# One step of a hybrid decoder: key scores on four column groups of TensorE, value pages on POOL's queue, a norm in token halves

## The chip, the cores and the metric

The kernel runs on one core of a Trainium2 chip. The metric is device time of one execution in microseconds, the median of several runs. A core has TensorE (PE in the profile; its weight loads are PEld), VectorE (DVE), ScalarE (ACT), GpSimd (POOL) and SyncE (SP), each with its own instruction queue. DMAs are issued from the queues of SP, ACT and POOL. PE's results go to PSUM, which has eight banks of 128 x 512 words. All data here is f32, and a matmul call of the kernel becomes two instructions in the trace, a transpose one.

## What is computed

One inference step for 512 new prompt tokens and 8 sequences of 4 new tokens, which have 1024 cached tokens each in pages of 128. Layer 0 is a convolution module and a mixture of experts, layer 1 differential attention with shared keys and values and a mixture of experts. The parts that the change touches, cut from the reference:

```python
def layernorm(x, g, b):
    mu = jnp.mean(xf, axis=-1, keepdims=True)
    xc = xf - mu
    y = xc * lax.rsqrt(jnp.mean(xc * xc, axis=-1, keepdims=True) + EPS)
    return y * g + b
# conv_module: GLU, depthwise conv of width 31, then
    h = jax.nn.silu(layernorm(conv, ln_g, ln_b))
    return h @ w_pw2 + b_pw2
# diff_scores_values, for prompt and sampled tokens:
    s = jnp.einsum('bqhcd,bkhcd->bhcqk', q, k) * (HEAD_DIM ** -0.5)
    s = jnp.where(dist >= 0, s - slopes * dist, NEG)
    p = jax.nn.softmax(s, axis=-1)
    a = p[:, :, 0] - lam * p[:, :, 1]
    return jnp.einsum('bhqk,bkhe->bqhe', a, v)
```

## The kernel before, in words

The kernel writes out each engine's queue by hand; semaphores that count finished pieces order the engines (`sem`, `at`).

**The convolution's norm** (lines 1740 to 1790 on PE, 1833 to 1842 on ACT, 1931 to 1942 on DVE). Channels lie on partitions in 8 tiles of 544 tokens, so the mean over channels is a matmul with a constant matrix (`all_tokens`, line 1180, two matmuls of 272 tokens per tile). After the last mean DVE centres the 8 tiles (line 1934), ACT squares them (1836), PE sums the squares, DVE adds epsilon (1936), ACT takes the root (1838), DVE the reciprocal of all 544 tokens (1938) and scales the tiles (1941), and ACT's SiLU (1841) makes the input of the second pointwise product (`pw2_rows`, line 1137), which PE starts with the first tile.

**The attention** first makes keys, values and queries. Then PE works in 33 units (`unit`, lines 483 to 507). A unit turns two key pages of a pair of sequences (`page_turned`, 465 to 473: eight transposes a page into banks 0 and 1, which DVE at line 890 and ACT at line 703 copy out as `kp`) and scores the two pages of the unit before (`page_scores`, 475 to 481). There the queries of one sequence, all 8 heads x 2 maps x 4 tokens, are the 64 columns of a stationary tile that is zero outside one head, the two sequences take two halves of PE's columns, and the 8 heads add up in PSUM:

```python
for h in heads:
    for j in range(2):
        mm = pe.matmul(ps[4 + p // 4][64 * j:64 * j + 64, c0:c0 + 128], qdec[:, 2 * pair + j, h, :], kp[n % 2][j][:, h, :], start=(h == 0), stop=(h == NH - 1))
```

Beside the first 24 units (48 pages, `PROMPT_PAGES`) PE does the prompt's attention, two items (a head and 128 queries) in three half-units: scores (line 430), which DVE biases and reduces (773), ACT's exponentials (644), DVE's weights (786 to 789), PE's turn of the weights (446) and product with the values (455). After eight units the four sequences' pair goes through a softmax on DVE and ACT, and `pair_turned` (line 527) turns its weights after the unit `LAG` = 2 later. When the prompt is done, its rows are scaled (`prompt_scaled`, line 820) and turned (565).

**Values.** From unit 26 on, `values_step` (line 544, 16 matmul instructions on four column groups) multiplies weights with the four value pages of a page number for four sequences: 6 steps inside the units, 2 more after them, then 8 for the second quad, each with the output projection's products (`wo_product`, line 587, 7.06 us each) in between. Steps below 8 have two places of four pages, the later ones three.

**Page loads** all go through SP's queue, in a written order (lines 963 to 1013): four key slots; each key page waits until the page four before it is turned. After the prompt, four value pages and two key pages alternate (line 969 issues them all, after a load of the page's number at 968), and a value load waits in the queue until its place is free, with the key pages behind it. The output weights (line 1000) come in two halves.

Of the kernel before, what the change touches and what calls it, by code (L numbers as in the profile page):

```python
# [30 lines left out]
KD = D // 128  # L31
SEQ = 512
NSEQ, DSEQ = 8, 4
# [14 lines left out]
EPS = 1e-6  # L48
# [25 lines left out]
def constants():  # L74
# [13 lines left out]
    row_s, row_c, row_ht = p // 64, p // 32 % 2, p % 32  # L88
# [6 lines left out]
    slope = 2.0 ** -(p // 4 % 8 + 1.0)  # L95
# [20 lines left out]
def program(nc, a, o, scratch):  # L116

    with ExitStack() as ctx:
        def sb(name, shape, dt=F32):
# [18 lines left out]
            "pe_conv": (("state_t", 2 * KD), ("pw1_mm", KD), ("last_t", 2), ("mean", 1), ("var", 1)),  # L138
            "dve_ln": (("centred", KD), ("var_eps", 1), ("scaled", KD)),
            "act_conv": (("sig", KD), ("last_rows", 4), ("sq", KD), ("ln_sd", 1), ("conv_h", KD)),  # L140
# [120 lines left out]
        qdec = RG(8192, 4096).rearrange("p (s h r) -> p s h r", s=NSEQ, h=NH)  # L261
# [7 lines left out]
        kp = [[RG(4096 + 1024 * (2 * b + j), 1024).rearrange("p (h n) -> p h n", h=NH) for j in range(2)] for b in range(2)]  # L269
# [73 lines left out]
        FIRST_O = FIRST_VALUES + 1  # L343

# [10 lines left out]
        def attention_pool(pool):  # L355

            pool.wait_ge(sem("v_mm"), at("v_mm", N_ROWS))
            pool.memset(RG(8192, 4096), 0.0).then_inc(sem("qzero"), 1)
            prompt_bias(pool)

        def attention_pe(pe):
# [1649 lines left out]
```

## Time and profile before

| | |
|---|---|
| median of 3 runs | 1369.54 us (1368.26 to 1370.23) |
| the profiled execution | 1370.45 us, span 1368.6 us |
| PE busy | 1217.5 us, 6066 matmul instructions |
| DVE, ACT, POOL busy | 475.4, 278.4, 128.8 us |
| DMA | 277.46 MB, 203 GB/s over the span |

Busy time is a share over all stages. What a stage costs is read from the timeline and the chain of waits of that stage. The end of a matmul is modelled, so the distance from one block's start to the next block's start says what a block takes.

### The profile page before, as it was taken

Reading aid. Unit: us, or ns where it says so; the run is one execution under the profiler, and the core shown is the slowest. Engines: PE = TensorE matmul, PEld = TensorE weight load, DVE = VectorE, ACT = ScalarE, POOL = GpSimd, SP = SyncE. Lnnn points to the kernel's source line nnn. Section 1 sums busy time; section 2 is a strip of 40 time slices with the busy share of each in tenths; the row PEclk is TensorE's granted clock in tenths of the full one; section 3 lists DMA queues with packets and bytes.
Section 4 is the critical chain, followed back from the end, with each engine's and each line's share of the span. In section 5 each row is a group of like instructions: output and inputs, shape, how many; then the busy total and the mean of one; then the engine's idle time right before and its main releaser. Section 6 shows DMA issues by size and latency. Waiting matters only on the chain.

```text
span 1368.6 us, 16280 instructions
## 1 busy us (share of the span) xinstructions
PE 1217.5 (89%) x6066; PEld 744.2 (54%) x6066; DVE 475.4 (35%) x1087; ACT 278.4 (20%) x726; POOL 128.8 (9%) x107
## 2 busy tenths in 40 slices
PE   4999979978999972999998999987999789999970
PEld 4888444544444432864686778765534644444430
DVE  3799641331222216001114666642204402222115
ACT  4015341110111112100103555441101101111102
POOL 0101500021000003000110101000000030001002
PEclk9999989969999995999999999998999699999995
DMA  9504550422999967201204545469988517999915
GB/s 314 222 9 107 174 189 0 146 105 78 355 370 365 365 249 242 73 0 46 100 14 138 163 147 164 140 238 359 390 318 287 201 62 269 370 366 370 344 57 201
DMA packets 139655, 277.46 MB, mean 203 GB/s; under 512 B 7415, under 2 KB 85432, under 8 KB 139558
## 3 DMA queue, kind: packets, MB, share of 16 engines
q1 hardware_dynamic: 126518, 231.77, 49.3%
q0 software_dynamic: 8160, 26.78, 5.5%
q10 hardware_dynamic: 4896, 17.83, 3.2%
q8 instruction: 52, 0.85, 0.3%
q14 instruction: 29, 0.24, 0.0%
HBM read 241.81 MB, written 35.41 MB: 203 GB/s over the span
## 4 chain that ended last, share of the span: by engine, by line
PE 80%; DVE 6%; DMA 6%; issue 3%; ACT 2%; POOL 2%; SPq 1%; POOLq 0%; ACTq 0%; DVEq 0%
PE banks L1180 18%; PE banks L1222 16%; PE banks L1240 8%; PE banks L1137 4%; PE banks L472 4%; PE banks L480 4%; PE banks L391 4%; PE banks L587 4%; PE banks L1212 2%; PE banks L1718 2%; PE banks L1191 2%; DMA work<-y_rows,slot_i 2%; PE banks L544 2%; DMA work<-in_cache_k 2%; PE banks L1083 1%
## 5 line engine op out<-in xcount | busy, mean ns | idle before, releaser
L1222 PE MATMUL banks<-ring,work 128*128 128x512 f32 x512 | 225.2, 593 | 5.9 <-DVE work L1451 5.9
L1180 PE MATMUL banks<-xT,ring 128*128 128x272 f32 x768 | 179.3, 394 | 0.8 <-DVE xT L1106 0.8
L1222 PEld LDWEIGHTS banks<-ring,work 128*128 128x128 f32 x512 | 97.0, 190 | 127.3 <-issue 127.3
L1180 PEld LDWEIGHTS banks<-xT,ring 128*128 128x128 f32 x768 | 145.0, 191 | 30.4 <-DVE xT L1106 1.0
L1451 DVE TENSOR_TENSOR work<-banks,par 128x512 f32<-128x512 f32 x64 | 41.2, 685 | 254.1 <-PE banks L1212 254.1
L1240 PE MATMUL banks<-ring,work 128*128 128x512 f32 x256 | 115.6, 594 | 2.0 <-ACT work L1308 2.0
L1896 DVE SCALAR_TENSOR_TENSOR xhat<-work,par,xhat 128x512 f32<-128x512 f32 x120 | 91.1, 809 | 1.6
L472 PE MATMUL banks<-con,work 128*128 128x128 f32 x512 | 73.7, 290 | 14.2 <-DMA work<-in_cache_k 11.5
L472 PEld LDWEIGHTS banks<-con,work 128*128 128x128 f32 x512 | 59.5, 148 | 32.8 <-issue 19.1
L480 PE MATMUL banks<-ring 128*64 128x128 f32 x1024 | 73.1, 288 | 0.0
L1240 PEld LDWEIGHTS banks<-ring,work 128*128 128x128 f32 x256 | 46.1, 190 | 48.8 <-issue 45.9
L1302 ACT ACTIVATE work<-banks 128x256 f32<-128x256 f32 x32 | 12.3, 384 | 276.8 <-PE banks L1222 276.8
L1137 PE MATMUL banks<-ring,xT 128*128 128x512 f32 x128 | 58.2, 619 | 6.8 <-ACT xT L1841 6.8
L480 PEld LDWEIGHTS banks<-ring 128*64 128x64 f32 x1024 | 57.5, 142 | 11.9 <-issue 10.6
L1175 PE MATMUL banks<-con 128*128 128x512 f32 x132 | 62.8, 637 | 0.0
L890 DVE COPY ring<-banks 128x512 f32<-128x512 f32 x64 | 44.2, 691 | 50.6 <-PE banks L472 50.2
L1180 PE MATMUL banks<-work,ring 128*128 128x272 f32 x256 | 60.5, 400 | 0.0
L703 ACT COPY ring<-banks 128x512 f32<-128x512 f32 x64 | 37.4, 584 | 96.7 <-PE banks L472 96.0
L587 PE MATMUL banks<-ring,xhat 128*128 128x512 f32 x128 | 56.6, 597 | 0.0
L1672 POOL DMA_INDIRECT work<-rows,tokrow x32 | 30.1, 942 | 275.7 <-PE banks L1212 271.8
L1180 PEld LDWEIGHTS banks<-work,ring 128*128 128x128 f32 x256 | 49.7, 194 | 10.5
L391 PE MATMUL banks<-ring,xT 128*128 128x512 f32 x128 | 55.1, 592 | 0.0
(258 smaller groups left out, 1289.4 us busy)
## 6 DMA issues: line engine op xcount, KB each, us to landing
ring<-in_moe_w_gate SPq DMA_DIRECT2D x34, 1024.0 KB, 8.5
ring<-in_moe_w_up SPq DMA_DIRECT2D x34, 1024.0 KB, 11.0
ring<-in_moe_w_down SPq DMA_DIRECT2D x34, 1024.0 KB, 13.6
work<-in_cache_k SPq DMA_DIRECT2D x64, 512.0 KB, 3.7
ring<-in_cache_v SPq DMA_DIRECT2D x52, 512.0 KB, 5.9
y_rows<-work ACTq DMA_DIRECT2D x34, 512.0 KB, 6.8
ring<-in_conv_w_pw SPq DMA_DIRECT2D x8, 1024.0 KB, 13.5
ring<-in_w_kv SPq DMA_DIRECT2D x4, 2048.0 KB, 10.9
```

The lines of the kernel that those rows point to most:

```text
L391: mm = pe.matmul(ps[n % 4][0:ROWS[i], :], xT[:, k, 128 * i:128 * i + ROWS[i]], w[:, k, :], start=(k == 0), stop=(k == KD - 1))
L472: mm = pe.transpose(ps[b][:, 128 * h:128 * h + 128], kring[:, g % 4, c0:c0 + 128], ident)
L480: mm = pe.matmul(ps[4 + p // 4][64 * j:64 * j + 64, c0:c0 + 128], qdec[:, 2 * pair + j, h, :], kp[n % 2][j][:, h, :], start=(h == 0), stop ...
L587: mm = pe.matmul(ps[WO_BANKS[n % 4]], oT[:, i, k, :], wo[c][:, k, :], start=(k == 0), stop=(k == KD - 1))
L890: v.tensor_copy(kp[n % 2][j][:, 0:4, :], ps[0][:, :].rearrange("p (h n) -> p h n", h=4)).then_inc(sem("kp0"), 1)
L1137: mm = pe.matmul(ps[PW2_BANKS[n % 4]], xT[:, k, 128 * i:128 * i + 128], w[c][:, k, :], start=(k == 0), stop=(k == KD - 1))
L1175: pe.matmul(ps[7], ident, con[:, 0:512], start=True, stop=True)
L1180: mm = pe.matmul(ps[b + c][:, 0:HTOK], w, x[:, k, HTOK * c:HTOK * c + HTOK], start=(k == 0), stop=(k == KD - 1))
L1222: mm = pe.matmul(ps[2 + par_][:, :], xgT[:, k, :], gu[:, k, :], start=(k == 0), stop=(k == KD - 1))
L1240: mm = pe.matmul(ps[5 + c][:, :], hT[:, f, :], dn[:, f, 512 * c:512 * c + 512], start=(f == 0), stop=(f == 1))
L1451: v.tensor_tensor(xgT[:, 4 * b:4 * b + 4, :], ps[b][:, :].rearrange("p (k s) -> p k s", k=4), gT[:, 4 * b:4 * b + 4].unsqueeze(2).broadcas ...
L1896: i = v.scalar_tensor_tensor(out, gp[:, m, x:x + SEQ], wdw[:, m, x:x + 1], out, ALU.mult, ALU.add)
```

## The change

Key scores: a step now takes half of the heads of four pages. Queries of four heads (2 maps x 4 tokens x 4 heads) are 32 columns, so two sequences and two groups of heads take four column groups, and the moving tile is 256 keys wide. `page_turned` turns half of a page's heads, so each page is turned in two units, and the pages have six slots. The constants' row order follows. Values are loaded by POOL's queue, with the same waits as before; SP loads key pages and, after page 56, the first half of the output weights. `pair_turned` moves behind the first page turns of the next unit, the rows' scaling to one tile behind each page copy, and the first output product into the last units. The layer norm runs mean, centring, squares, variance, root, reciprocal, scaling and SiLU over tokens 0 to 271 and 272 to 543 (272 = `HTOK`); the second pointwise product's first four row blocks start with the first half. ACT's loops there take the halves in the same order: all squares, both roots, then all SiLUs. The scores of the new keys take the four column groups too.

```diff
-    row_s, row_c, row_ht = p // 64, p // 32 % 2, p % 32
+    row_s, row_c, row_ht = p // 64, p // 16 % 2, 16 * (p // 32 % 2) + p % 16
...
-        qdec = RG(8192, 4096).rearrange("p (s h r) -> p s h r", s=NSEQ, h=NH)
+        qdec = RG(8192, 2048).rearrange("p (s h r) -> p s h r", s=NSEQ, h=NH)
...
-        kp = [[RG(4096 + 1024 * (2 * b + j), 1024).rearrange("p (h n) -> p h n", h=NH) for j in range(2)] for b in range(2)]
+        kp = [[RG(4096 + 1024 * (2 * b + j), 1024).rearrange("p (h n) -> p h n", h=4) for j in range(2)] for b in range(2)]
+        N_KEYS = 6
+        def key_page(g):
+            return RG(10240 + 1024 * (g % N_KEYS - 4), 1024) if g % N_KEYS >= 4 else kring[:, g % N_KEYS, :]
...
+        FIRST_WO = FIRST_O + KD // 2
...
-            pool.memset(RG(8192, 4096), 0.0).then_inc(sem("qzero"), 1)
+            pool.memset(RG(8192, 2048), 0.0).then_inc(sem("qzero"), 1)
             prompt_bias(pool)
+            cvv = a["cache_v"].rearrange("n p h e -> n p (h e)")
+            n_pool = a["cache_v"].shape[0]
+            def page_in(dst, entry, s):
+                reg = pool.value_load(pages[0:1, entry], min_val=0, max_val=n_pool - 1)
+                pool.dma_start(dst, cvv[bass.ds(reg, 1)].rearrange("a p d -> p (a d)")).then_inc(s, 16)
+            def values_in(n):
+                if n == NPAGE:
+                    for b in range(2):
+                        pool.wait_ge(sem(f"kturned{b}"), at(f"kturned{b}", 2 * N_UNITS))
+                elif n > NPAGE:
+                    pool.wait_ge(sem("pv_mm"), at("pv_mm", n - 2))
+                elif n - 1 > 0:
+                    pool.wait_ge(sem("pv_mm"), at("pv_mm", n - 1))
+                if n == 0:
+                    pool.wait_ge(sem("prompt_done"), at("prompt_done", 1))
+                for j in range(4):
+                    entry = NSEQ * NPAGE + 4 * n + j
+                    page_in(value_page(n, j), slice(entry, entry + 1), sem(f"vpage{value_place(n)}"))
+            for n in range(2 * NPAGE):
+                values_in(n)
...
-            def page_turned(g):
-                pe.wait_ge(sem(f"kpage{g % 4}"), at(f"kpage{g % 4}", 16 * (g // 4 + 1)))
-                for b in range(2):
-                    if g > 0:
-                        pe.wait_ge(sem(f"kp{b}"), at(f"kp{b}", g))
-                    for h in range(4):
-                        c0 = 128 * (4 * b + h)
-                        mm = pe.transpose(ps[b][:, 128 * h:128 * h + 128], kring[:, g % 4, c0:c0 + 128], ident)
-                    mm.then_inc(sem("kturned_half"), 1) if b == 0 else mm.then_inc(sem("kturned"), 1)
-            def page_scores(n, heads):
-                pair, p = divmod(n, NPAGE)
-                c0 = 128 * (p % 4)
-                for h in heads:
-                    for j in range(2):
-                        mm = pe.matmul(ps[4 + p // 4][64 * j:64 * j + 64, c0:c0 + 128], qdec[:, 2 * pair + j, h, :], kp[n % 2][j][:, h, :], start=(h == 0), stop=(h == NH - 1))
+            def page_turned(k, i):
+                n, half = divmod(k, 2)
+                g = 4 * n + i
+                if half == 0:
+                    pe.wait_ge(sem(f"kpage{g % N_KEYS}"), at(f"kpage{g % N_KEYS}", 16 * (g // N_KEYS + 1)))
+                if 2 * k + i // 2 > 0:
+                    pe.wait_ge(sem(f"kp{i % 2}"), at(f"kp{i % 2}", 2 * k + i // 2))
+                for q in range(4):
+                    h = 4 * (q // 2) + 2 * half + q % 2
+                    mm = pe.transpose(ps[i % 2][:, 128 * q:128 * q + 128], key_page(g)[:, 128 * h:128 * h + 128], ident)
+                mm.then_inc(sem(f"kturned{i % 2}"), 1)
+            def page_scores(k, q):
+                n, half = divmod(k, 2)
+                pair, p = divmod(n, 4)
+                c0 = 256 * (p % 2)
+                for j in range(2):
+                    for g in range(2):
+                        r0 = 64 * j + 32 * g
+                        mm = pe.matmul(ps[4 + p // 2][r0:r0 + 32, c0:c0 + 256], qdec[:, 2 * pair + j, 4 * g + 2 * half + q, :], kp[k % 2][j][:, 2 * g + q, :],
+                                       start=(half == 0 and q == 0), stop=(half == 1 and q == 1), tile_position=(0, r0))
                 return mm
...
-                        page_turned(2 * n + j)
+                        page_turned(n, 2 * j)
+                        page_turned(n, 2 * j + 1)
+                    if n % NPAGE == LAG + 1 and n > NPAGE and j == 0:
+                        pair_turned(n // NPAGE - 1)
...
-                        mm = page_scores(n - 1, range(4 * j, 4 * j + 4))
+                        mm = page_scores(n - 1, j)
...
-            wait_turned(pe, "o", dec=False)
-            pe.wait_ge(sem("w_o0"), at("w_o0", 16))
-            wo_product(0)
+            for n in range(N_UNITS + 1):
+                unit(n)
+                pair, p = divmod(n, NPAGE)
+                if p == 6 and pair < 4:
+                    new_scores(pair)
+                if 0 <= n - FIRST_VALUES < 6:
+                    values_step(0, n - FIRST_VALUES)
+                if 0 <= n - FIRST_O < KD // 2:
+                    for k in (2 * (n - FIRST_O), 2 * (n - FIRST_O) + 1):
+                        prompt_turned(k)
+                if n == FIRST_WO:
+                    wait_turned(pe, "o", dec=False)
+                    pe.wait_ge(sem("w_o0"), at("w_o0", 16))
+                    wo_product(0)
...
-                    act.wait_ge(sem("kturned"), at("kturned", 2 * n + j + 1))
+                    act.wait_ge(sem("kturned1"), at("kturned1", 2 * n + j + 1))
                     if n - 1 > 0:
                         act.wait_ge(sem("dec_scores"), at("dec_scores", n - 1))
-                    act.copy(kp[n % 2][j][:, 4:8, :], ps[1][:, :].rearrange("p (h n) -> p h n", h=4)).then_inc(sem("kp1"), 1)
+                    act.copy(kp[n % 2][1][:, :, 128 * j:128 * j + 128], ps[1][:, :].rearrange("p (h n) -> p h n", h=4)).then_inc(sem("kp1"), 1)
+                    if n % NPAGE == LAG + 1 and n > NPAGE and j == 0:
+                        turned_weights(n // NPAGE - 1)
...
-                v.wait_ge(sem("osd"), at("osd", 1))
-                link(v, v.reciprocal(att["orstd"], att["osd"]))
             def prompt_scaled(i):
+                if i == 0:
+                    v.wait_ge(sem("osd"), at("osd", 1))
+                    link(v, v.reciprocal(att["orstd"], att["osd"]))
...
-                    v.wait_ge(sem("kturned_half"), at("kturned_half", 2 * n + j + 1))
+                    v.wait_ge(sem("kturned0"), at("kturned0", 2 * n + j + 1))
                     if n - 1 > 0:
                         v.wait_ge(sem("dec_scores"), at("dec_scores", n - 1))
-                    v.tensor_copy(kp[n % 2][j][:, 0:4, :], ps[0][:, :].rearrange("p (h n) -> p h n", h=4)).then_inc(sem("kp0"), 1)
+                    v.tensor_copy(kp[n % 2][0][:, :, 128 * j:128 * j + 128], ps[0][:, :].rearrange("p (h n) -> p h n", h=4)).then_inc(sem("kp0"), 1)
+                    if 1 <= n - PROMPT_PAGES // 2 <= 2:
+                        prompt_scaled(2 * (n - PROMPT_PAGES // 2 - 1) + j)
                 if 2 * n == PROMPT_PAGES:
                     prompt_end()
                     prompt_heads()
-                if 1 <= n - PROMPT_PAGES // 2 <= 2:
-                    for i in range(2):
-                        prompt_scaled(2 * (n - PROMPT_PAGES // 2 - 1) + i)
+                if n == FIRST_WO:
+                    row_added(v, "wo", "ffn1", WO_BANKS, 0)
...
+            def half_mean(m, c, b, x):
+                return pe.matmul(ps[b + c][:, 0:HTOK], C("mean"), x[:, m, HTOK * c:HTOK * c + HTOK], start=(m == 0), stop=(m == KD - 1))
...
+            for c in range(2):
+                for m in range(3, KD):
+                    if c == 0:
+                        ready(m)
+                    mm = half_mean(m, c, 6, cv)
+                mm.then_inc(sem("mean"), 1)
+            for c in range(2):
+                for m in range(KD):
+                    pe.wait_ge(sem("sq"), at("sq", KD * c + m + 1))
+                    mm = half_mean(m, c, 0, sq)
+                mm.then_inc(sem("var"), 1)
...
+            centre(0)
+            centre(1)
+            v.wait_ge(sem("centred"), at("centred", 2 * KD))
+            variance(0)
+            inverse(0)
+            for m in range(4):
+                scale(0, m)
+            variance(1)
+            for m in range(4, KD):
+                scale(0, m)
+            inverse(1)
             for m in range(KD):
-                v.tensor_tensor(halves(cv[:, m, :]), halves(cv[:, m, :]), two_banks(6), ALU.subtract).then_inc(sem("centred"), 1)
-            v.wait_ge(sem("var"), at("var", 1))
-            v.tensor_scalar(halves(lnr), two_banks(0), EPS, None, ALU.add).then_inc(sem("var_eps"), 1)
-            v.wait_ge(sem("ln_sd"), at("ln_sd", 1))
-            link(v, v.reciprocal(lnr, lnr))
-            v.wait_ge(sem("centred"), at("centred", KD))
-            for m in range(KD):
-                v.tensor_tensor(cv[:, m, :], cv[:, m, :], lnr, ALU.mult).then_inc(sem("scaled"), 1)
+                scale(1, m)
...
             def page(g):
-                sp.wait_ge(sem("kturned"), at("kturned", g - 3))
-                page_in(ck, kring[:, g % 4, :], slice(g, g + 1), sem(f"kpage{g % 4}"))
+                if g >= N_KEYS:
+                    n, i = divmod(g - N_KEYS, 4)
+                    sp.wait_ge(sem(f"kturned{i % 2}"), at(f"kturned{i % 2}", 2 * (2 * n + 1) + i // 2 + 1))
+                page_in(ck, key_page(g), slice(g, g + 1), sem(f"kpage{g % N_KEYS}"))
             wo = a["attn_w_o"][0].rearrange("(k p) n -> p k n", p=128)
             def projection(c):
+                if c == 0:
+                    sp.wait_ge(sem("prompt_done"), at("prompt_done", 1))
                 sp.dma_start(RG(4096 * c, 4096).rearrange("p (k n) -> p k n", k=KD), wo[:, :, 512 * c:512 * c + 512]).then_inc(sem(f"w_o{c}"), 16)
-            key_groups(1, PROMPT_PAGES // 4 + 1)
-            sp.wait_ge(sem("prompt_done"), at("prompt_done", 1))
-            for n in range(6):
-                values_in(n)
-                for g in range(2):
-                    page(PROMPT_PAGES + 4 + 2 * n + g)
-            projection(0)
-            values_in(6)
-            values_in(7)
+            for g in range(PROMPT_PAGES + N_KEYS):
+                page(g)
+            for g in range(PROMPT_PAGES + N_KEYS, NSEQ * NPAGE):
+                page(g)
+                if g == PROMPT_PAGES + 8:
+                    projection(0)
             sp.wait_ge(sem("dec_scores"), at("dec_scores", N_UNITS))
             projection(1)
...
```

## Rows read from the trace of the kernel before

**Rows 1.** The page, section 4: the chain that ended last, shares by engine.
```profile
PE 80%; DVE 6%; DMA 6%; issue 3%; ACT 2%; POOL 2%; SPq 1%; POOLq 0%; ACTq 0%; DVEq 0%
```

**Rows 2.** Busy time in 20 us stretches: PE, PEld, DVE, ACT, POOL; granted clock, DMA share, GB/s.
```profile
820.00:840.00 20.00, 20.00 (x225) 15.95 (x223) 13.45 (x45) 10.53 (x34) 2.45 (x1) 1.00 0.51 161
...
900.00:920.00 20.00, 14.77 (x149) 12.39 (x151) 10.38 (x19) 7.86 (x17) 0.00 (x0) 0.91 0.86 320
```

**Rows 3.** Timeline of PE in the first stage: start us, us, engine line, operation.
```profile
744.92 1.09 PE L480 MATMUL banks<-ring 128*64 128x128 f32 x16
...
745.95 0.55 PE L446 MATMUL banks<-con,ring 128*128 128x128 f32 x3
```

**Rows 4.** Timeline of PE: the output projection's sampled rows, four column groups.
```profile
1050.01 3.66 PE L1126 MATMUL banks<-ring,work 128*32 128x256 f32 x64
```

**Rows 5.** Timeline, DVE and PE: one prompt item's scoring, weights and turn.
```profile
824.91 0.69 DVE L773 CUSTOM_DVE_ANT_0 ring<-banks,ring 128x512 f32<-128x512 f32 x1 [0.59 <-PE banks L430]
...
828.47 0.75 DVE L789 SCALAR_TENSOR_TENSOR ring<-ring,small 128x512 f32<-128x512 f32 x1
...
830.24 0.66 PE L446 MATMUL banks<-con,ring 128*128 128x128 f32 x4
```

**Rows 6.** Chain of waits, 895 to 1060 us: start us, us, what.
```profile
895.68 0.87 PE banks L472 x8
...
906.35 5.58 DMA work<-in_cache_k
...
945.12 5.75 DMA work<-in_cache_k
...
965.49 1.85 PE banks L544 x16
...
997.82 1.85 PE banks L544 x16
...
1030.62 3.57 PE banks L544 x32
```

**Rows 7.** Waits in the attention: who waited for whom, us in total, times, longest.
```profile
PE banks L527 <- ACT ring L664: 2.9, 2, 1.6
```

**Rows 8.** Timeline of SP's queue: the first value loads.
```profile
901.97 3.60 SPq L969 DMA_DIRECT2D ring<-in_cache_v  x4
```

**Rows 9.** Line 969 on SP's queue: duration ns min/median/max, first and last start.
```profile
L969 SPq DMA_DIRECT2D ring<-in_cache_v x52: 332/333/342, 902.0 to 1025.4; - x52
```

**Rows 10.** DMA rate in 40 slices of 890 to 1060 us.
```profile
GB/s 144 132 115 280 360 417 410 44 310 383 418 353 234 351 412 414 388 400 348 369 391 402 408 410 398 28 213 332 419 346 388 417 349 9 113 361 384 351 379 354
```

**Rows 11.** Line 1665 on POOL: duration ns min/median/max, first and last start.
```profile
L1665 POOL DMA_DIRECT2D tokrow<-owner x2: 589/590/592, 310.5 to 1106.2; - x2
```

**Rows 12.** Timeline, POOL and DVE: gathers at the end of the first experts.
```profile
522.50 0.94 POOL L1695 DMA_INDIRECT work<-y_rows,slot_i  x1 [2.05 <-DVE resid L1499]
...
523.33 1.28 DVE L1498 SCALAR_TENSOR_TENSOR resid<-work,small,resid 128x1024 f32<-128x1024 f32 x1 [1.10 <-DMA work<-y_rows,slot_i]
...
523.74 1.68 POOL L1695 DMA_INDIRECT work<-y_rows,slot_i  x1 [0.30 <-issue]
```

**Rows 13.** Timeline of the convolution's norm: PE, DVE, ACT.
```profile
175.52 4.85 PE L1180 MATMUL banks<-xhat,con 128*128 128x272 f32 x20
...
180.41 5.13 DVE L1934 TENSOR_TENSOR xhat<-xhat,banks 128x544 f32<-128x544 f32 x8 [20.16 <-PE banks L1180]
...
181.87 7.60 PE L1180 MATMUL banks<-work,con 128*128 128x272 f32 x32 [1.50 <-ACT work L1836]
...
186.25 1.28 ACT L1838 ACT_TABLE_LOAD   x1
...
190.96 3.55 DVE L1938 RECIPROCAL work<-work 128x544 f32<-128x544 f32 x1 [0.72 <-ACT work L1838]
...
196.29 1.19 PE L1137 MATMUL banks<-ring,xT 128*128 128x512 f32 x1 [6.82 <-ACT xT L1841]
```

More of the change, by code:

```diff
@@ L510, in new_scores @@
                 pe.wait_ge(sem("dscored"), at("dscored", 3 * pair + 1))
-                for h in range(NH):
+                for q in range(4):
                     for j in range(2):
-                        mm = pe.matmul(ps[4][64 * j:64 * j + 64, 0:NDEC], qdec[:, 2 * pair + j, h, :], kT[:, h, SEQ:NTOK], start=(h == 0), stop=(h == NH - 1))
+                        for g in range(2):
+                            r0 = 64 * j + 32 * g
+                            mm = pe.matmul(ps[4][r0:r0 + 32, 0:NDEC], qdec[:, 2 * pair + j, 4 * g + q, :], kT[:, 4 * g + q, SEQ:NTOK], start=(q == 0), stop=(q == 3), tile_position=(0, r0))
                 mm.then_inc(sem("new_scores"), 1)
@@ L566, in prompt_turned @@
                 mm.then_inc(sem("t_o"), 1)
-            for n in range(N_UNITS + 1):
-                unit(n)
-                pair, p = divmod(n, NPAGE)
-                if p == 6 and pair < 4:
-                    new_scores(pair)
-                if p == LAG and pair > 0:
-                    pair_turned(pair - 1)
-                if 0 <= n - FIRST_VALUES < 6:
-                    values_step(0, n - FIRST_VALUES)
-                if 0 <= n - FIRST_O < KD // 2:
-                    for k in (2 * (n - FIRST_O), 2 * (n - FIRST_O) + 1):
-                        prompt_turned(k)
             wo = [RG(4096 * c, 4096).rearrange("p (k n) -> p k n", k=KD) for c in range(2)]
@@ L711, in attention_act @@
                     exp_pair(pair)
-                if pair >= 0 and p == LAG:
-                    turned_weights(pair)
                 if 0 <= n - FIRST_O < KD // 2:
@@ L969, in page_in @@
                 sp.dma_start(dst, src[bass.ds(reg, 1)].rearrange("a p d -> p (a d)")).then_inc(s, 16)
-            for u in range(4):
-                page_in(ck, kring[:, u, :], slice(u, u + 1), sem(f"kpage{u}"))
-            def key_groups(first, end):
-                with sp.Fori(first, end) as g:
-                    for u in range(4):
-                        sp.wait_ge(sem("kturned"), at("kturned", 4 * g + (u - 3)))
-                        page_in(ck, kring[:, u, :], bass.ds(4 * g + u, 1), sem(f"kpage{u}"))
@@ L1720, in conv_product, with ready @@
                 mm.then_inc(sem("pe_taps"), 1)
-            def mean(m):
+            def half_mean(m, c, b, x):
+                return pe.matmul(ps[b + c][:, 0:HTOK], C("mean"), x[:, m, HTOK * c:HTOK * c + HTOK], start=(m == 0), stop=(m == KD - 1))
+            def ready(m):
                 if m in PE_CONV:
@@ L1764, in _ @@
             conv_product(3)
-            for m in range(3, KD):
-                mm = mean(m)
-            mm.then_inc(sem("mean"), 1)
-            for m in range(KD):
-                pe.wait_ge(sem("sq"), at("sq", m + 1))
-                mm = all_tokens(pe, 0, C("mean"), sq, m)
-            mm.then_inc(sem("var"), 1)
+            for c in range(2):
+                for m in range(3, KD):
+                    if c == 0:
+                        ready(m)
+                    mm = half_mean(m, c, 6, cv)
[5 more added lines that the diff above has]
+                mm.then_inc(sem("var"), 1)
             for c in range(2):
@@ L1833, in _, with tokens @@
             conv_tile(3)
[L1834 to L1841 removed]
+            def tokens(c):
+                return slice(HTOK * c, HTOK * c + HTOK)
+            for c in range(2):
+                for m in range(KD):
+                    act.wait_ge(sem("centred"), at("centred", KD * c + m + 1))
+                    act.activation(sq[:, m, tokens(c)], cv[:, m, tokens(c)], ACT.Square).then_inc(sem("sq"), 1)
+            for c in range(2):
+                act.wait_ge(sem("var_eps"), at("var_eps", c + 1))
+                act.activation(lnr[:, tokens(c)], lnr[:, tokens(c)], ACT.Sqrt).then_inc(sem("ln_sd"), 1)
+            for c in range(2):
+                for m in range(KD):
+                    act.wait_ge(sem("scaled"), at("scaled", KD * c + m + 1))
+                    act.activation(xT[:, m, tokens(c)], cv[:, m, tokens(c)], ACT.Silu, bias=P("ln_b")[:, m:m + 1], scale=P("ln_g")[:, m:m + 1]).then_inc(sem("conv_h"), 1)
             for i in range(NT):
```

52 lines of the change are left out of this document (22 added, 30 removed).

## The prediction

> **What bounds the kernel now.** I read the chain of waits first: the matrix engine (PE) carries 80% of it [rows 1], so a change counts where it shortens PE's own work or a wait of PE. Then the busy time of 20 us stretches through the attention [rows 2]: from 820 to 840 us PE is busy throughout, DVE 13.45 and ACT 10.53 of 20 us, DMA at half; from 900 PE falls to 14.77 and DMA rises to 0.86. So the attention has two stages with different limits: one bound by PE (prompt attention beside the first 48 key pages, until 895.68 [rows 6]) and one in which PE waits for pages. The PE timeline shows what a page costs in the first stage: eight transposes, then 16 matmuls of line 480 from 744.92 to 745.95, 1.03 us, with no idle time between blocks [rows 3]. One execution is the base: its span is 1368.6 us, its time 1370.45, 0.9 above the median of 1369.54; I take the sum of the changes off the median.
>
> **Scores on four column groups.** Before, a page costs 16 matmul instructions of 64 x 128 columns; after, a step of half the heads for four pages costs 8 instructions of 32 x 256, and there are as many steps as there were pages. The nearest row has just that shape and four groups side by side: line 1126, 64 instructions in 3.66 us [rows 4], or 16 rounds of four at 0.229. Two rounds are 0.46. By columns the old block is 8 rounds of two at 0.114, 0.92, which leaves 0.11 of its 1.03 for the change-over; the new one is 0.57 and saves 0.46. The 512 transposes stay. From 744.92 to 895.68 there are 45 of these blocks: 45 x 0.46 = 20.7 us. The bounds are nothing, if four groups do no better than two, and 45 x (1.03 - 0.46) = 26. The other 19 blocks lie in the second stage, where I count them as nothing: PE waits for pages there.
>
> **What can eat it.** DVE's share of 13.45 in 20 gives 101 us of work for these 150.8 us, which would shrink to 130, so DVE does not become the bound by its sum. Its chain is closer: the widest prompt item starts its scoring on DVE at 824.91, goes through ACT's exponentials and ends as weights at 828.47 + 0.75 = 829.22; PE turns them at 830.24 [rows 5]. PE thus has 1.02 us in hand, and two score blocks lie between PE's score matmuls and this turn, 0.92 of it. The slack falls to 0.1: no wait yet, but none to spare once per head. Pages: a group of four is now held for two units, two of the six slots are ahead, and the next two pages are asked for about three half-units (6 us or more) before they are turned; a page took 5.58 and 5.75 us where DMA was busy [rows 6], so this is nearly covered too. I charge 3 us for both (0 to 10). The pair turns, moved behind a unit's first page turns, meet weights that are ready: PE waited 2.9 us in two of them [rows 7], which goes; ACT's copy of the turned weights now stands ahead of its next exponentials, which is in the 3. Row scaling moves by a unit on DVE and its wait for the root goes behind two page copies: nothing, hidden by PE. Stage one: -20.7 - 2.9 + 3 = **-20.6**.
>
> **Values on POOL's queue.** Before, values and keys share SP's queue, and four page issues take 3.60 us, from the first one's start to the last one's end [rows 8], and the DMA instruction is 0.33 of it [rows 9]: (3.60 - 0.33) / 3 = 1.09 a page, 0.76 of that the load of the page number and its arithmetic. A key page behind a values wait is what PE waits for: three such waits on the chain, the first and last 5.58 and 5.75 [rows 6]. After, key pages wait for nothing but their slot, and the limit is DMA itself: after the prompt's end come 24 value pages for the first six steps, 10 key pages and half of the output weights, 34 x 0.524 + 2.1 = 19.9 MB. Full slices moved some 410 GB/s [rows 10], so 49 us. The stage starts at 895.68 (call it T). The first values are issued at T + 6.3 now [rows 8] and I take T + 5, since the unit is shorter; with 2 us until the transfers run, an estimate, the sixth step's values are there at T + 56 and the step ends at T + 58. Before it ended at 965.49 + 1.85, T + 71.7. That is 13.7 won. Some of it is given back. The first output product now stands before the last unit's scores and no longer covers the last pair's softmax, nor the load of the second half of the output weights; DVE waits for that product ahead of the new keys' scores. Together 0 to 6, I take 4.
>
> The tail is the open price. POOL issues with instructions that the trace has in other forms: a plain DMA of a small table took 0.59 [rows 11], an indirect DMA of a 128 x 1024 tile 0.94, with 0.30 idle before the next [rows 12]. With SP's 0.76 for the rest, a page is 0.76 + 0.59 = 1.35 at least and 0.76 + 0.94 + 0.30 = 2.0 at most without disturbance. I take 1.65, the middle, as the row with the same bytes has no number load and the one with the same form has few bytes. Four pages then take 6.6 us in place of 4.4. From the ninth step's end (997.82 + 1.85) five refills follow one another, each released by a step: 33 us, and 5.75 to land like the later page, against 32.7 until the sixteenth step starts (the second half of the 3.57 at 1030.62) [rows 6]: a wait of 6. Behind POOL's waits stands only the next layer's token scatter, far later; SP's next loads wait for the last values product as before. Stage two: -13.7 + 4 + 6 = **-3.7**, from -13 (1.35 a page, nothing given back) to +3 (2.0: 40 + 5.75 - 32.7, a wait of 13).
>
> **The norm in token halves.** Now the chain is: means to 180.4, centring 5.13, squares behind it, variances 7.60 from 181.87, then root, reciprocal 3.55 from 190.96, and the product starts at 196.29 [rows 13]. After, the first half's mean ends after half of its 4.85, at 177.9. DVE centres 16 half tiles; each lies between half of 0.64 and all of it, I take 0.39 for the fixed part: to 184.2. Variances of half 0 need half of 7.60 after the means: 184.2. Then 0.4 for epsilon, a table load and a root on ACT (1.7, from 184.7), a reciprocal of 1.8, four scalings (1.6), epsilon and root of the second half (0.8), since ACT makes both roots before it loads the table again (1.3), and the first 0.45 of activation: 192.4. **-3.9**, from 0 to -6; the second half hides behind the first half's product (32 matmuls per half).
>
> **Sum**: -20.6 - 3.7 - 3.9 = -28.2; 1369.5 - 28.2 = 1341.
>
> **A rule against it.** One indirect DMA on POOL took 1.68 in place of 0.94 while DVE worked on two tiles in SBUF [rows 12]. The Trainium skill, page "SBUF — State Buffer", section "SBUF: two separate sides", says that descriptors of a DMA issued from POOL are built by GpSimd and stop while DVE holds the port pair that the two share. By that rule every page under such a DVE operation would cost what the stretched row shows, and the sum would be the slow rival's below; by the undisturbed rows it is the one above.
>
> **Rivals.**
> - POOL becomes the bound, and the kernel slower. Place: the 64 value pages. At p us a page the end is T + 5 + 64p + 6 + 21 (what follows the last load now: 1050.01 + 3.66 less 1032.4 [rows 4, 6]), against T + 158 now. With 24.5 won elsewhere it decides from p = 2.35. If every issue is stretched like the one at 523.74 [rows 12], p = 0.76 + 1.68 + 0.30 = 2.74 and the time 1369.5 - 24.5 + 49 = 1394. Against it: DVE has little work in this stage, and most of it reads PSUM.
> - The softmax chain or the pages take PE's place in stage one and half of its gain is lost: 1351. For it: the slack of 0.1; against it: only one of four items is that close.
> - POOL at 2.0 to 2.35: 1348 to 1369.
> - The change does not do what it says: column groups overlap only in twos, the score blocks stay as they are: 1362. Against it: rows 4.
>
> **How the numbers follow.** The forecast's own case 0.60 (1327 to 1348, with the bounds of its terms), the chain or pages 0.17, POOL at 2.0 to 2.35 0.10, groups in twos 0.06, POOL beyond 0.07. The range 1327 to 1357 takes in the first two and part of the third; left out are 1362, POOL's upper end and beyond, and a little below: 0.2. About 0.2% (2.7 us) is what a measurement of this kernel can tell from no change. Faster 0.91, same 0.02, slower 0.07.
>
> **What would show it.** The block of line 480's successor at about 0.57 us with four starts at once; PE without idle time until a unit 24 that starts some 20 us earlier; waits of PE for values in place of key pages after it; POOL's page pitch near 1.65, and PE waiting for values in the last steps; the convolution's product starting near 192. I am wrong if PE idles between score blocks in stage one, or if the last values land more than 30 us after the ninth step.

## The result and the profile after

The kernel after takes 1355.82 us, the median of 4 runs (1354.53 to 1356.16), against 1369.3 (1368.26 to 1370.23) before: a ratio of 0.9899 [0.9884, 0.9913]. It is 13.5 us faster where 28.2 were forecast, near the upper end of the range. The profiled executions, 1370.45 and 1354.53, differ by 15.9, and the parts of that can be read off. Up to the first turn of a key page the kernel is 6.0 us earlier (734.61 to 728.63; the norm gives 4.1 of it, and the rest is not told from scatter, as variants with the same code up to there reach that turn between 725.9 us in e7 and 733.2 in e12); the first stage, to the first turn of the 49th page, falls from 162.9 to 143.5 (-19.4); the second, to the end of the output projection's sampled rows, **grows** from 156.2 to 165.6 (+9.5); what follows is unchanged (314.9 and 315.0).

PE's share of the chain falls and DMA's rises against [rows 1]. The page, section 4, of the kernel after:
```profile
PE 75%; DMA 8%; DVE 7%; issue 4%; ACT 3%; POOL 2%; POOLq 0%; SPq 0%; ACTq 0%; DVEq 0%
```
PE's timeline in the first stage (start us, us, line) answers to [rows 3]: a block of eight score matmuls from 743.17 to 743.74, 0.57 us in place of 1.03, as forecast.
```profile
743.17 0.64 PE L512 MATMUL banks<-ring 128*32 128x256 f32 x8
743.74 0.44 PE L474 MATMUL banks<-con,ring 128*128 128x128 f32 x2
```
The convolution's norm (timelines of DVE and PE) answers to [rows 13]: a reciprocal of half the tokens takes 1.85 in place of 3.55, and the product starts at 192.18, 4.1 us earlier.
```profile
178.01 5.65 DVE L1969 TENSOR_TENSOR xhat<-xhat,banks 128x272 f32<-128x272 f32 x16 [17.92 <-PE banks L1740]
...
185.91 1.85 DVE L1977 RECIPROCAL work<-work 128x272 f32<-128x272 f32 x1 [1.49 <-ACT work L1869]
...
192.18 5.15 PE L1153 MATMUL banks<-ring,xT 128*128 128x512 f32 x8 [4.65 <-ACT xT L1873]
```
So the loss is in the second stage. The chain of waits there answers to [rows 6]: in place of the waits for key pages of 5.58 and 5.75 there are longer ones, for values (9.68, 8.29), for a key page (16.28) and for the second half of the output weights (19.07). Each such figure is the transfer's time from issue to landing; PE is idle for part of it. By who waited for whom, PE's idle time in the stage was 10.9 us for key pages and 0.3 for values before; it is now 7.5 for key pages, 5.0 for values and 10.2 for the weights, and 3.1 are put down to a copy of DVE's, at a place where e7 below waits 3.5 for a key page. So PE's idle time for values and for weights is added to that for key pages, which with those 3.1 is hardly less.
```profile
880.16 9.68 DMA ring<-in_cache_v
...
894.35 16.28 DMA ring<-in_cache_k
...
920.52 8.29 DMA ring<-in_cache_v
...
936.49 1.72 PE banks L582 x16
938.21 7.07 PE banks L612 x16
946.34 19.07 DMA ring<-in_attn_w_o
965.45 16.24 PE banks L612 x32
```
Busy time by stretch says how much is idle time of PE. Columns: stretch, its length, PE, PEld, DVE, ACT, POOL, granted clock, DMA share, GB/s. The kernel before, to the end of the sixth values step and from there:
```profile
897.51:967.34 69.83, 57.68 (x574) 42.17 (x574) 21.69 (x38) 17.68 (x34) 0.00 (x0) 0.90 0.88 327
967.34:1053.67 86.33, 86.04 (x438) 35.03 (x437) 18.97 (x46) 8.45 (x19) 0.00 (x0) 1.00 0.87 322
```
The kernel after, to the end of the sixth step, to the landing of those weights, and from there:
```profile
872.16:938.21 66.05, 49.42 (x447) 27.45 (x443) 21.39 (x37) 17.70 (x35) 14.90 (x28) 0.90 0.89 341
938.21:965.45 27.24, 15.58 (x99) 6.76 (x99) 6.28 (x16) 3.48 (x7) 8.44 (x16) 0.83 0.99 382
965.45:1037.80 72.35, 71.80 (x323) 27.91 (x323) 12.77 (x32) 4.97 (x12) 10.55 (x20) 0.97 0.67 244
```
In the first six steps PE has 8.3 us less work and 4.5 us more idle time (66.05 - 49.42 against 69.83 - 57.68). In the middle stretch it is idle for 11.7 us, 10.2 of them for the weights (PE's timeline):
```profile
965.45 2.93 PE L612 MATMUL banks<-ring,xhat 128*128 128x512 f32 x3 [10.19 <-DMA ring<-in_attn_w_o]
```
In the last it is idle for 0.55 us: the tail that the prediction charged with 6 costs next to nothing, as POOL's page takes 0.53 busy and comes every 1.14 us, not 1.65 (POOL's timeline, beside [rows 8]):
```profile
944.37 0.53 POOL L370 DMA_DIRECT2D work<-in_cache_v  x1 [0.69 <-issue]
945.50 0.53 POOL L370 DMA_DIRECT2D work<-in_cache_v  x1 [0.61 <-issue]
```
What DMA did while PE waited for the weights is in its own view of 946.34 to 965.45 us (packets and rate; queue, packets, MB, share; issues with median us to landing). DMA was full, and nearly three quarters of it moved values for the ninth to eleventh steps (q0 is POOL's queue), which PE could use only behind the products of those weights (q1 is SP's):
```profile
DMA packets 2581, 7.71 MB, mean 403 GB/s; under 512 B 187, under 2 KB 187, under 8 KB 2581
...
q0 software_dynamic: 1541, 5.61, 73.9%
q1 hardware_dynamic: 1040, 2.10, 28.7%
```
From 966 to 984 us DMA then stood nearly idle, all places of values being full:
```profile
966.00:984.00 18.00, 18.00 (x53) 7.06 (x55) 1.90 (x5) 1.15 (x2) 0.00 (x0) 0.89 0.14 57
```
The Trainium skill, page "DMA: Bandwidth & Descriptors", section "Queues, rings and completion order", says that each DMA engine takes turns between the queues it has work for, packet by packet. The trace agrees: the ten pages that POOL issued behind those 2.1 MB did not wait for them, and moved beside them.

### The profile page after: what moved, and what is told of

Its sections match the earlier page's. It is cut to its first block, busy times and chain, and to the rows that moved or that the text cites. A ratio compares the mean times of both kernels' runs of the same rounds, so it can differ in the third digit from the quotient of the medians.

```text
span 1352.8 us, 15184 instructions
## 1 busy us (share of the span) xinstructions
PE 1188.8 (88%) x5554; PEld 695.6 (51%) x5554; DVE 475.4 (35%) x1105; ACT 280.4 (21%) x743; POOL 161.6 (12%) x171
## 4 chain that ended last, share of the span: by engine, by line
PE 75%; DMA 8%; DVE 7%; issue 4%; ACT 3%; POOL 2%; POOLq 0%; SPq 0%; ACTq 0%; DVEq 0%
PE banks L1197 18%; PE banks L1239 16%; PE banks L1257 8%; PE banks L1153 4%; PE banks L419 4%; PE banks L612 4%; PE banks L502 3%; PE banks L1229 2%; PE banks L1735 2%; PE banks L1208 2%; DMA ring<-in_cache_v 2%; PE banks L582 2%; PE banks L1099 2%; POOL owner L1679 1%; PE banks L512 1%
## 5 line engine op out<-in xcount | busy, mean ns | idle before, releaser
L612 PE MATMUL banks<-ring,xhat 128*128 128x512 f32 x128 | 58.9, 616 | 10.2 <-DMA ring<-in_attn_w_o 10.2
L502 PE MATMUL banks<-con,work 128*128 128x128 f32 x352 | 50.0, 285 | 13.6 <-DMA work<-in_cache_k 6.9
L1045 ACT ACTIVATE junk<-resid 128x1024 f32<-128x1024 f32 (+1 forms) x25 | 26.4, 1056 | 139.8 <-DVE resid L1175 87.1
L502 PEld LDWEIGHTS banks<-con,work 128*128 128x128 f32 x352 | 39.0, 144 | 29.6 <-issue 15.6
L1482 DVE COPY work<-banks 128x512 f32<-128x512 f32 x32 | 22.1, 691 | 90.1 <-PE banks L1257 90.1
## 6 DMA issues: line engine op xcount, KB each, us to landing
ring<-in_moe_w_up SPq DMA_DIRECT2D x34, 1024.0 KB, 10.9
ring<-in_moe_w_down SPq DMA_DIRECT2D x34, 1024.0 KB, 13.7
```

The costliest lines, as they stand in the source:

```text
L502: mm = pe.transpose(ps[i % 2][:, 128 * q:128 * q + 128], key_page(g)[:, 128 * h:128 * h + 128], ident)
L612: mm = pe.matmul(ps[WO_BANKS[n % 4]], oT[:, i, k, :], wo[c][:, k, :], start=(k == 0), stop=(k == KD - 1))
```

## The experiments

**The theories.** Order: on one queue transfers run in the order of their issue, which is the order in which PE needs them; with values on a queue of their own, transfers that PE needs later take DMA from those it needs next. Rivals: POOL's issuing is slow in itself; the first output product's new place is what costs; the six key slots, freed in fours, make the key waits.

Times of variants spread by up to 19 us between executions of one kernel, while before stays at a median of 1370.2 to 1370.8 beside all of them. I therefore give, beside the time, the second stage in the profiled execution (from the first turn of the 49th page to the end of the sampled rows) and PE's idle time in it. Neither hangs on when the stage starts, but its length hangs on the granted clock: e8, which changes nothing in that stage, has 154.5 us with 13.7 idle at a clock of 0.98, the kernel before 156.2 with 12.4 at 0.96. Differences of 2 us or less are not told apart here.

**e1, values back on SP's queue.**
```diff
 (POOL)  - for n in range(2 * NPAGE): values_in(n)
 (SP)    + for n in range(6):
         +     values_in(n)
         +     if n < 5: page(54 + 2 * n); page(55 + 2 * n)
         + projection(0); values_in(6); values_in(7)
           sp.wait_ge(sem("dec_scores"), at("dec_scores", N_UNITS))
           projection(1)
         + for n in range(8, 16): values_in(n)
```


> The kernel after, with the value pages back on SP's queue in the order of before (four value pages, two key pages, and so on; first half of the output weights behind step 5's values, second half ahead of step 8's). Order theory (on one queue transfers arrive in the order PE needs them; with values on a queue of their own they take DMA from key pages and output weights that PE needs sooner): stage two falls from 167 us to between 152 and 158, as before, and the time from 1355.8 to between 1341 and 1347. Theory that POOL's issue itself is slow: the same time, since POOL issues none. Theory that the six key slots in groups of four make the key waits: stage two stays near 167 and the time between 1353 and 1358.


1338.41 us, ratio 0.9775 [0.9737, 0.9813]; second stage 149.0, idle 14.3. It gains somewhat more than the order theory said; the theory of the slots falls, since the six slots are all there; beside a second queue they are not tested by themselves.

**e2, the second half of the output weights first.**
```diff
 if n == NPAGE:
     ...
+    pool.wait_ge(sem("w_o1"), at("w_o1", 16))
```


> The kernel after, with one wait more: POOL starts step 8's values only when the second half of the output weights has landed. Order theory: PE's wait of 10.2 us for that half shrinks to under 3, nothing else grows because DMA stood idle from 966 to 984 us anyway: 1345 to 1351. Theory that POOL's issue is slow: values come later still, 1356 to 1364. Theory that the earlier first output product costs it: that half still starts at the same time behind that product, so 1352 to 1356.


1343.07 us, 0.9785 [0.9757, 0.9813]; second stage 156.0, idle 19.0. A wait more made the kernel 13 us faster. That half now takes 9.48 from issue to landing in the chain, not 19.07, and PE has no idle stretch over 2 us there.

**e3, the first half later.**
```diff
-if g == PROMPT_PAGES + 8:
+if g == NSEQ * NPAGE - 1:
     projection(0)
```


> The kernel after, with the first half of the output weights issued behind the last key page instead of behind page 56. Order theory: 2 MB (some 5 us of DMA at 404 GB/s) no longer lie ahead of the key pages that PE waits for from 900 us on, the half still lands before its product at 938 us: 1350 to 1354. POOL-issue theory and product theory: within 1 us of 1355.8.


1351.57 us, 0.9849 [0.9820, 0.9879]; second stage 164.2, idle 27.2. The time is as the order theory expected, but the stage is only 1.4 shorter than after, which is inside the scatter: a small term at most.

**e5, values on POOL's queue alone**, in the kernel before (old scores, four slots, old norm, product in its old place; the first half of the output weights stands behind page 56, as in the change).
```diff
 (SP)    - values_in(n), interleaved with page(...)
 (POOL)  + for n in range(2 * NPAGE): values_in(n)
```


> The kernel before, with one part of the change alone: its value pages are issued by POOL, key pages and output weights stay on SP, with four key slots as before. Order theory: slower than before, 1373 to 1385, with PE's longest waits in stage two for key pages and for the second half of the output weights. The prediction's own step (DMA itself is the limit, values on their own queue lift it): 1356 to 1366. POOL-issue theory: slower, 1373 to 1390, with PE's longest waits for values and DMA well under 400 GB/s while they last.


1371.38 us, 1.0009 [0.9990, 1.0027]; second stage 154.3, idle 12.1. Every theory missed: it neither gains what the prediction promised nor loses. One key page takes 18.08 us in its chain, two value waits 9.2 each, yet PE's idle time is the 12.4 of before. There is sharing, and here it is not worse than SP's blocking.

**e4, the first output product back** behind the last unit (its row added behind the last pair's weights, as before), values on POOL.
```diff
-    if n == FIRST_WO:
-        wait_turned(pe, "o", dec=False)
-        pe.wait_ge(sem("w_o0"), at("w_o0", 16))
-        wo_product(0)
+wait_turned(pe, "o", dec=False)
+pe.wait_ge(sem("w_o0"), at("w_o0", 16))
+wo_product(0)
 values_step(0, 6)
```


> The kernel after, with the first output product alone back behind the last unit, as before; values stay on POOL. Theory that its new place costs it (the second half of the output weights starts one product, 7 us, later, and nothing of PE's covers its load): PE's wait of 10.2 us for that half falls to under 4, time 1345 to 1350. Theory that only the sharing of DMA between the two queues costs it: that half still lands some 20 us after its issue, the wait stays over 8, time 1353 to 1357.


1344.66 us, 0.9795 [0.9747, 0.9843]; second stage 157.2, idle 19.9. The product's place costs 8.4 us of the stage beside values on POOL. So this rival holds as a second cause, and it meets the first in one wait: e2 and e4 each take it away.

**e6, all three edits**: the diffs of e2, e3 and e4 together, values on POOL.


> The kernel after with three edits at once and the values still on POOL: step 8's values wait for the second half of the output weights, the first half is issued behind the last key page, the first output product is back behind the last unit. If the order of the transfers and not POOL's queue costs the time, this comes as low as the values on SP's queue (1338.4): 1333 to 1341. If a queue of POOL's own costs something in itself, it stays over 1344.


1343.80 us, 0.9813 [0.9750, 0.9876]; second stage 153.8, idle 16.0. Between the two expectations: the three overlap, and 3.6 us more idle time than with one queue are left, now in waits for values of 9.5 to 11.2 us.

**e7, the diffs of e1 and e4 together**: all on SP's queue, the product behind the last unit.


> The values on SP's queue in the order of before (1338.4), and the first output product back behind the last unit too. Its wait for the first half of the output weights (12.05 us in the chain) is shortened by the last unit's work, and that product again covers the second half's load: 1331 to 1337. If the product's place is worth nothing when the values are on SP: 1337 to 1340.


1332.45 us, 0.9717 [0.9673, 0.9761]; second stage 146.4, idle 12.4: the lowest median of all, 23 us below the kernel after, and no execution of it (1325.63 to 1338.77) comes near 1354. Its stretches, to the end of the sixth step and from there:
```profile
869.17:930.73 61.56, 49.19 (x450) 28.62 (x450) 21.57 (x39) 17.70 (x35) 0.00 (x0) 0.89 0.99 369
930.73:1015.53 84.80, 84.80 (x422) 33.63 (x413) 18.98 (x46) 8.45 (x19) 0.00 (x0) 1.00 0.90 329
```
PE does the same work as after in the first stretch (49.2 and 49.4 us), but DMA moves 369 GB/s in place of 341, and in the second PE never waits.

**e8, the norm alone**, and **e10, scores, slots and moved turns alone**, each in the kernel before, values and product in their old places.
```diff
 (e8)   - mean(m), all_tokens(pe, 0, C("mean"), sq, m)
        + half_mean(m, c, 6, cv), half_mean(m, c, 0, sq), with DVE's and ACT's token halves
 (e10)  + page_turned(k, i), page_scores(k, q), new_scores, pair_turned, prompt_scaled,
          N_KEYS = 6, qdec and row tables as in the change
```


> The kernel before, with the norm in two token halves alone. The prediction's term: the product starts 3.9 us earlier, the time falls by 3 to 5.5 us against the kernel before (1364 to 1366.5 where that takes 1369.3). Rival: the halves' gain is absorbed behind the products that follow: within 1.5 us of before.


1365.30 us, 0.9952 [0.9932, 0.9971]: the term holds.


> The kernel before with the scores on four column groups, the six key slots and the moved pair turns and row scaling alone: values on SP's queue in the order of before, first output product in its old place, norm of before. The prediction's term for stage one is -20.6, for the units of stage two it counted on the groups only through DMA. If stage one is all that they give: 1347 to 1351. If the earlier release of key slots and places also shortens stage two, as the run with values on SP's queue and the old place of the product (1332.5) says, less the norm's 4.9: 1334 to 1341.


1339.90 us, 0.9782 [0.9748, 0.9815]: 30.4 below before, more than the whole forecast. First stage 144.0; second stage, with its columns as above:
```profile
877.49:1024.48 146.99, 134.49 (x867) 61.52 (x863) 40.55 (x85) 26.17 (x54) 0.00 (x0) 0.95 0.93 344
```
PE is busy 134.5 in place of 143.7 us and idle 12.5 in place of 12.4. The 19 score blocks of that stage, 19 x 0.46 = 8.7 us, came off whole. In its first six steps PE is idle for 11.5 of 60.9 us, with DMA's share at 0.98 and 369 GB/s, where before had 12.2 of 69.8, 0.88 and 327. The six slots have no visible part in it: SP's queue waits in the stage for 0.3 us until a key slot is free (0.5 before), and for 31.8 (39.1) until PE's values steps free a place.

**e9, one queue, but POOL's**: the stage's key pages and output weights go to POOL too, in e7's order (the diff is against e7).
```diff
 (SP)    - for n in range(6): values_in(n) ... projection(1) ... values_in(15)
 (POOL)  + the same lines, with pool in place of sp
```


> The order that gave 1332.5 (values, key pages and output weights of stage two interleaved on one queue, first output product behind the last unit), but that one queue is POOL's instead of SP's, from the 55th key page on; SP issues none of them. If POOL's issuing costs nothing in itself and two queues sharing DMA is the harm: 1328 to 1340, with key-page waits of 5 to 8 us as with SP's. If what POOL issues is slow in itself (its page pitch of 1.14 us, or the transfers): over 1344.


1338.92 us, 0.9774 [0.9734, 0.9814]; second stage 150.3, idle 16.3. PE waits for both pages of a pair before it turns the first, here and in e11; the other kernels wait page by page. The chain has the short waits for keys that SP's queue gave, and one for the second half of the output weights, for which PE is idle 0.5 us:
```profile
885.77 6.08 DMA work<-in_cache_k
...
904.09 5.75 DMA ring<-in_cache_k
...
921.59 5.67 DMA work<-in_cache_k
...
944.76 10.76 DMA ring<-in_attn_w_o
```
POOL issues everything and still comes within 4 us of SP in the stage. Its time alone would not part it from e4, whose interval overlaps.

**e11, the queues swapped**: key pages and output weights of the stage on POOL's queue, values on SP's, the first output product behind the last unit.
```diff
 (SP)    + for n in range(16): values_in(n)
 (POOL)  + for g in range(54, 64): page(g); projection(0) after page 56
         + wait dec_scores; projection(1)
```


> The two queues with their parts swapped: values of stage two on SP's queue, key pages from the 55th on and both halves of the output weights on POOL's, each at the point and behind the waits that it has in the kernel after; first output product behind the last unit. If two queues that share DMA are the harm, whichever engine issues: stage two (first turn of unit 24 to the end of the sampled output rows) near the 157.2 us that it took with values on POOL and the product at the same place, 154 to 160, PE idle in it 16 to 22 us, time 1340 to 1350. If values issued by POOL are the harm: 146 to 150 us, idle near 12, time 1331 to 1340.


1347.36 us, 0.9832 [0.9795, 0.9870]; second stage 158.4, idle 19.8. This tells the two apart: SP issues the values, and the stage is as long as with POOL issuing them (157.2), and 8.1 longer than in e9, which waits for the same pairs of pages. The key pages take 8.6 to 9.3 us in the chain, 5.7 to 6.1 in e9, and there are waits for values of 12:
```profile
878.95 9.34 DMA work<-in_cache_k
...
898.73 12.02 DMA ring<-in_cache_v
...
918.50 8.63 DMA work<-in_cache_k
...
943.00 11.86 DMA ring<-in_cache_v
```

**e12, keys one place ahead** in e7's order.
```diff
 for n in range(6):
-    values_in(n)
     if n < 5: page(54 + 2 * n); page(55 + 2 * n)
+    values_in(n)
```


> All on SP's queue with the first output product behind the last unit (1332.5; stage two 146.4 us, PE idle 11.7), and each pair of key pages one place earlier, ahead of the values it stood behind. If PE's three idle stretches of 3 to 4 us for key pages are the order's: they shrink to under 2 each, stage two 141 to 145. If DMA's rate sets that stretch, the waits move to the values and stage two stays within 2 us of 146.4.


1336.78 us, 0.9731 [0.9695, 0.9768]; second stage 145.1, idle 14.8. The waits for keys are gone from the chain, and 6.70 and 6.34 for values and 11.31 for output weights stand there, as expected if DMA's rate sets this stretch (its share in the first six steps is 0.97, at 374 GB/s); e7 is not told from e12.

Second stage by kernel, us, values' queue and product's place:
```
                          product early   product behind the units
values SP, rest SP        149.0 (e1)      146.4 (e7)
values POOL, rest SP      165.6 (after)   157.2 (e4)
values SP, rest POOL                      158.4 (e11)
all POOL                                  150.3 (e9)
```

## Why the prediction was wrong

- **Scores in the first stage, -20.6: held.** The block is 0.57, the stage 19.4 shorter; column groups do run four at a time. PE's busy time in the stage fell from 158.1 to 136.3. Its idle time rose from 4.8 to 7.3, though the 2.9 before the pair turns are down to 0.3: that is 5.0 where 3 (0 to 10) was charged for the softmax chain and pages. The sign that I named, PE idle between score blocks, came in small: 3.7 us in eight waits for DVE's page copies, 1.5 in two before.
- **Norm, -3.9: held**; product 4.1 earlier, and the kernel 4.9 shorter with the norm alone (e8).
- **The 19 blocks of the second stage, counted as nothing "where PE waits for pages": wrong.** e10 shows -9.2 us of PE's work there, with the idle time unchanged. My reading: a page is asked for when a place is freed, and PE frees it, so that work which PE sheds between waits brings the next request forward and the wait keeps its length. DMA had room for that, 0.88 busy in the first six steps before and 0.98 in e10; that more would come off there is not shown.
- **"Key pages wait for nothing but their slot, and the limit is DMA itself", -13.7: the step that failed.** The first six steps became 3.8 us shorter, and 8.3 us of work had gone. These 9.9 us too few are most of the 13.2 by which the second stage missed: it came to +9.5 where -3.7 was forecast, outside its own bounds of -13 to +3. I took a sum of bytes over a full rate and did not ask whose bytes come first. The sum was short besides: not 19.9 MB but 22.6 moved in this stretch, with 28 value pages issued and not 24. And where DMA was 0.99 busy on one queue (e7) it moved 369 GB/s, not 410, and the stretch took 61.6 us, 8.3 less than before. SP's blocking, which I read as the cost, was also what kept DMA on the page that PE needed next. Without it the same DMA carries more kinds at once, each lands later (a key page 16.28 us, 5.58 to 5.75 before [rows 6]), PE frees places later, and DMA runs dry between: 341 GB/s at a share of 0.89. e11 against e9 and e7 shows that beside the new scores the second queue is the cause, not the engine that issues.
- **The product's place, +4 (0 to 6): right cause, too small.** From the sixth step's end to the stage's end the kernel took 13.3 us more (86.33 to 99.59), where this and the tail were charged with 10. e4 puts the place at 8.4 beside values on POOL, 2.7 alone (e1 against e7). I had seen that the product no longer covers the load of the second half, but not that ten pages of values would share DMA with that load: 19.07 from issue to landing, 10.5 in e7. The products behind that wait took 16.24 for 32 matmuls, 13.93 in e7, with the clock at 0.89 of full speed, 2.3 us more.
- **The tail, +6: next to nothing.** POOL's pitch is 1.14, below my lower bound of 1.35, and PE is idle 0.55 us in 72. The sign that I named for being wrong, last values over 30 us behind the ninth step, came (the last is issued 26 us after it and lands about 6 later) and meant nothing: output products covered it.
- **The rule against it**, "SBUF: two separate sides" of "SBUF — State Buffer" in the Trainium skill: no issue was held up. The 64 of them last 0.53, the longest 0.63; DVE works little in this stage. Nothing here shows how it would be where DVE is busy.
```profile
L370 POOL DMA_DIRECT2D ring<-in_cache_v x52: 527/527/627, 876.7 to 1009.8; - x52
```
- None of the rivals had the mechanism. I had a slow POOL, with two prices, and a lost first stage; a fast POOL that fills DMA with the wrong pages I had not thought of. That 1355.82 lies inside 1327 to 1357 is luck: the range reached so far for a lost first stage and a slow POOL, and neither came.

Open: why values on POOL's queue cost nothing in the kernel before (e5, -1.9 in the stage, inside the scatter) and 10.8 beside the new scores (e4 against e7). That PE's 8.3 us more work in the first six steps leaves room for late pages is an argument, not shown; the six slots, which are freed in groups, differ between the two pairs as well. Open, too, are the 3.9 between e9 and e7: POOL's issuing, the waits for pairs of pages, or spread.

## What to carry to other kernels

A queue that blocks is also a priority. Before splitting loads over two queues, list what is in flight at each wait of the bounding engine, and hold back what it needs later until what it needs next has landed; one added wait gained 13 us here. And where the bounding engine itself frees the buffers, its shed work can count in full, even in a stage that looks bound by DMA, as far as DMA has room left (0.88 busy here before, 0.98 after the work had gone).

## What the hardware showed unexpectedly

Two queues don't divide DMA by need, nor evenly by bytes: while 2.1 MB on SP's queue were in flight, POOL's moved 5.6. By packets it is 1541 to 1040, as POOL's carry 3.6 KB on average and SP's 2.0. The time also follows PE's granted clock from one execution to the next: the four of e7 have 1325.63, 1331.15, 1333.76 and 1338.77 us at mean clocks of 0.955, 0.950, 0.948 and 0.945. The length of the idle time doesn't say what it costs: e12 is idle for 14.8 us of the stage at a clock of 0.99 and busy for 130.4, e7 for 12.4 at 0.95 and 134.0.
```profile
876.49:1021.63 145.14, 130.39 (x867) 60.33 (x863) 40.47 (x85) 26.15 (x54) 0.00 (x0) 0.99 0.92 349
```
